# Token tiles kept in SBUF for the in-projection, and the sample tile's attention with queries as the moving operand

## The edit

- The nine token tiles are loaded once, turned, squared and summed on the chip (ACT, DVE, PE) for their norm, scaled by POOL in place, and stay in SBUF (two in h and y, seven in the pool) for all in-projection groups. The scratch copy in DRAM, its 42 loads and the loads for the statistics go.
- w_in has four slots for its first four slices and two afterwards; w_in, w_out and w_q are laid out by the host so that a partition reads one stretch. The query weights come by single sides of 512 KB, through five slots for the sample tile and three for prompt tile 0. z is staged in two buffers instead of four, and two PSUM banks instead of four.
- Sample attention and retention: before, the queries (or weights) of a stream lay in a block of zeros (own4), and eight matmuls of 128 rows added up into one result. Now the cache or the state is the stationary operand and the 16 queries of a stream the moving one, which gives the result turned; it is copied and turned back by a transpose, or added by a product with the identity.
- The sample's new states are summed in a thread of their own (the steps of AT_STATE). s0 and the state output hold the zero blocks, 2 MB each way.
- The sample tile's rows: DVE adds rows 3 to 123 (121 of 128) instead of 0 to 123; its gathers use six ring slots instead of seven. G0 goes from 214 to 170, the front of prompt tile 0 has a table of its own (AT_FIRST), and the z groups are spread over steps G0 + 2 to G0 + 115.

```diff
...
 RING = 7
+RING_FIRST = 6
...
-G0 = 214
+G0 = 170
...
+SLOT = [n % RING_FIRST if n < CHOSEN else (n - CHOSEN) % RING for n in range(STEPS_ALL)]
...
 AT_SAMPLE = dict(
-    load=8, rope=(23, 24, 25, 26), rota=34, qkT=47, qkT_copy=(49, 50), sc=52, sw1=54, scT=54, sw0=62, qTd=52,
-    sm=(62, 63, 70, 71), mx=73, exp=74, pT=(78, 79, 80, 81), pT_copy=(83, 84), st=94, o=85, oa=95,
-    S=94, gn=(96, 99, 102), gstd=103, ret=(112, 115), cat=122, catT=124, catT_copy=125, y=126, y_per=3, x_load=90,
-    x1=141, ms=142, rstd=145, h=145, hT=148, hT_copy=149, q=150, cand=190, sc16=191, width=198, exp_gate=199,
-    rank=202, pick=((201, 202, 203), (205, 206, 207)), gate=210)
+    rope=(20, 21, 22, 23), rota=31, qkT=27, qaT=35, qkT_copy=(29, 37), qTd=33, swT=41, swT_copy=49, sc=48, sw1=51, scT=51,
+    sw0=54, oTr=57, oTr_copy=62, sm=(54, 55, 57, 58), mx=60, exp=61, pT=(63, 64, 65, 66), pT_copy=(68, 69), o=71,
+    oTa=73, oTa_copy=78, gn=(75, 76, 77), gstd=79, oa=80, ret=(80, 81), cat=83, catT=87, catT_copy=88, y=90, y_per=3,
+    x_load=66, x1=102, ms=103, rstd=105, h=106, hT=107, hT_copy=108, q=110, q_per=2, wide=0, cand=148, sc16=149, sc_per=1,
+    width=151, exp_gate=154, rank=156, pick=((153, 154, 155), (157, 158, 159)), gate=162)
...
+AT_VALUES = (79, 79, 87, 87, 93, 93, 104, 104)
+AT_STATE = (84, 85, 89, 89, 101, 101, 104, 105)
+AT_STATE_SUM = (87, 87, 93, 93, 104, 104, 110, 110)
...
-Z_SLOTS = (((8, 11), (15, 18), (22, 25), (29, 31), (33, 36), (40, 43))
-           + ((48, 69), (70, 138), (140, 142), (180, 182), (184, 187), (190, 193))
-           + ((197, 200), (204, 208))
-           + tuple((G0 + 3 * i, G0 + 3 * i + 1) for i in range(40)))
+Z_SLOTS = (((9, 11), (14, 17), (19, 21), (24, 25), (29, 32), (36, 38))
+           + ((67, 144), (145, 146), (147, 148), (149, 150), (151, 152), (153, 154))
+           + tuple((G0 + 2 + 11 * i // 4, G0 + 3 + 11 * i // 4) for i in range(42)))
...
+W_SLOT = (0, 1, 2, 3) + (0, 1) * 7
...
+Q_SLOT = tuple(i % 5 for i in range(SIDES)) + tuple(i % 3 for i in range(SIDES))
...
 def on_dve(n):
     j, k = divmod(n, CHOSEN)
     if j == 0:
-        return k < 124
+        return k > 2 and k < 124
...
-        w_q = pool[:, :].rearrange("p (k n) -> p k n", k=KC)
-        w_slots = [pool[:, i * 4096:(i + 1) * 4096] for i in range(2)]
-        q_slots = [pool[:, 8192 + i * 2048:8192 + (i + 1) * 2048].rearrange("p (k n) -> p k n", k=KC) for i in range(2)]
-        hT_slots = [pool[:, 12288 + i * 1024:12288 + (i + 1) * 1024].rearrange("p (k t) -> p k t", k=KC) for i in range(2)]
-        q_first = [ring[:, i:i + 2048].rearrange("p (k n) -> p k n", k=KC) for i in (12288, 0, 7168, 9216)]
-        z_out = [pool[:, 14336 + i * 512:14336 + (i + 1) * 512] for i in range(4)]
+        w_q = pool[:, :].rearrange("p (s k n) -> p s k n", s=SIDES, k=KC)
+        tokens = [pool[:, i * 1024:(i + 1) * 1024].rearrange("p (k t) -> p k t", k=KC) for i in range(TILES - 2)]
+        w_slots = [pool[:, 7168:11264], pool[:, 11264:15360], ring[:, 8192:12288], ring[:, 0:4096]]
+        q_slots = [pool[:, 15360:16384]] + [ring[:, i:i + 1024] for i in (12288, 13312, 9216, 10240)]
...
-        kcT = ring[:, 0:2048].rearrange("p (k b w) -> p k b w", k=KV, b=STREAMS)
-        vc = ring[:, 2048:3072].rearrange("p (b e) -> p b e", b=STREAMS)
-        S0 = ring[:, 3072:7168].rearrange("p (q b e) -> p q b e", q=PAIRS, b=STREAMS)
-        own4 = ring[:, 7168:11264].rearrange("p (q b t) -> p q b t", q=PAIRS, b=STREAMS)
-        vm = [ring[:, 11264 + i * 512:11264 + (i + 1) * 512].rearrange("p (b e) -> p b e", b=STREAMS) for i in range(2)]
+        S0 = ring[:, 0:4096].rearrange("p (q b e) -> p q b e", q=PAIRS, b=STREAMS)
+        kcT = ring[:, 4096:6144].rearrange("p (k b w) -> p k b w", k=KV, b=STREAMS)
+        vc = ring[:, 6144:8192].rearrange("p (b g n) -> p b g n", b=STREAMS, g=KV)
+        vm = [ring[:, 8192 + i * 512:8192 + (i + 1) * 512].rearrange("p (b e) -> p b e", b=STREAMS) for i in range(2)]
+        turned = ring[:, 11264:12288]
+        oTr = turned[:, 0:512]
+        oTa = turned[:, 512:1024]
...
+        tokens = [t[:, :].rearrange("p (k t) -> p k t", k=KC) for t in (h, y)] + tokens
+        squares = [x[:, :], w_out[:, 0, :]]
+        z_out = [gain_final[:, i * 512:(i + 1) * 512] for i in range(2)]
...
-                for u in range(2):
-                    yield 0
-                    eng.wait_ge(xT_loaded[u], 16)
-                    eng.tensor_tensor(hT_slots[u], hT_slots[u], spread(gainT[:, :], 2, P), ALU.mult).then_inc(hTm_ready, 1)
+                for u in range(TILES):
+                    yield 30 if u else 0
+                    eng.wait_ge(squared, u + 1)
+                    eng.tensor_tensor(tokens[u], tokens[u], spread(gainT[:, :], 2, P), ALU.mult).then_inc(tokens_ready, 1)
...
-                    g = Z_FIRST_OF_X[u]
-                    i = Z_GROUPS[g][2] - 2
-                    yield max(Z_SLOTS[g][0] - 8, Z_SLOTS[Z_LAST_OF_X[u - 2]][1] + 1)
-                    eng.wait_ge(z_psum, Z_LAST_OF_X[u - 2] + 1)
-                    eng.wait_ge(hTm_stored[i % 2], 16 * (i // 2 + 1))
-                    eng.dma_start(hT_slots[u % 2], dr["hTm"][i]).then_inc(xT_loaded[u % 2], 16)
...
+            def constants():
+                yield 19
+                eng.dma_start(kcT, dr["kcT"]).then_inc(kcT_loaded, 16)
+                eng.dma_start(vc, dr["vc2"]).then_inc(sample_loaded, 16)
+                yield 20
+                for u in range(1, TILES):
+                    eng.dma_start(tokens[u], dr["xT"][ORDER[u]]).then_inc(xT_loaded[u], 16)
+                yield 28
+                eng.wait_ge(z_psum, 4)
+                eng.dma_start(S0, dr["s0"]).then_inc(sample_loaded, 16)
+                yield 44
+                eng.dma_start(gain_ffn[:, :], dr["norm_ffn"].partition_broadcast(P)).then_inc(gain_ffn_loaded, 16)
+                eng.dma_start(keys[:, :, :], dr["keysT"]).then_inc(keys_loaded, 16)
+                yield 66
+                eng.wait_ge(reduced, TILES - 1)
+                eng.dma_start(w_out[:, :, :], dr["w_out"]).then_inc(w_out_loaded, 16)
...
+            def token_sums():
+                for u in range(TILES):
+                    yield (7, 53, 53, 56, 56, 56, 56, 67, 67)[u]
+                    if u == 0:
+                        eng.wait_ge(squared, 1)
+                        for k in range(KC):
+                            mm = eng.matmul(bank(3)[:, 0:1], squares[0][:, k * P:(k + 1) * P], ones[:, :], start=(k == 0),
+                                            stop=(k == KC - 1))
+                    else:
+                        eng.wait_ge(reduced, u)
+                        mm = eng.matmul(bank(3)[:, u:u + 1], diag[u % 2][:, :], ones[:, :], start=True, stop=True)
+                    mm.then_inc(ss_psum, 1)
...
-                            if u < 2:
-                                eng.wait_ge(hTm_ready, u + 1)
-                            else:
-                                eng.wait_ge(xT_loaded[u % 2], 16 * (u // 2 + 1))
-                            if g >= 4:
-                                eng.wait_ge(z_ready, g - 3)
+                            eng.wait_ge(w_slice_loaded[W_SLOT[i]], 16 * W_TIMES[i])
+                            eng.wait_ge(tokens_ready, j + 1)
+                            if g >= 2:
+                                eng.wait_ge(z_ready, g - 1)
                         for k in range(half * KC // 2, (half + 1) * KC // 2):
-                            mm = eng.matmul(bank(g % 4)[:, 0:w], hT_slots[u % 2][:, k, :], rows[:, k, :],
+                            mm = eng.matmul(bank(g % 2)[:, 0:w], tokens[j][:, k, :], rows[:, k, :],
...
+            def states():
+
+                for hh in range(HEADS):
+                    yield AT_STATE[hh]
+                    q = hh // 2
+                    eng.wait_ge(vm_ready, hh + 1)
+                    if hh == 0:
+                        eng.wait_ge(oTa_ready, 2)
+                    if hh >= 2:
+                        eng.wait_ge(S_ready, hh - 1)
+                    eng.matmul(bank(2 + hh % 2), kd[:, q * P:(q + 1) * P], vm[hh % 2].rearrange("p b e -> p (b e)"),
+                               start=True, stop=True).then_inc(st_psum, 1)
...
+                    yield at(j, "swT")
+                    eng.wait_ge(qkT_ready, 4)
+                    eng.wait_ge(kcT_loaded, 16)
+                    for r in range(2):
+                        half = slice(64 * r, 64 * r + 64)
+                        out = bank(6 + r).rearrange("p (q t) -> p q t", q=PAIRS)
+                        for g in range(KV):
+                            for b in range(STREAMS):
+                                own = slice(DEC * b, DEC * (b + 1))
+                                mm = eng.matmul(out[:, 2 * g:2 * g + 2, own], kcT[half, g, b, :],
+                                                qaT[half, 2 * g:2 * g + 2, own], start=True, stop=True)
+                    mm.then_inc(swT_psum, 1)
...
```

(121 more changed lines are left out.)

415 lines of the change are left out of this document (175 added, 240 removed).

## What the kernel has to compute

```python
z = rmsnorm(x) @ w_in                                   # 1024 -> 2816
ret = retention(q, k, v, state)                         # 8 heads of 64; sample: one state per stream
att = sink_attention(qa, [cache_k, ka], [cache_v, va])  # window 128; sample: one cache per stream
x = x + concat(silu(g) * groupnorm(ret), att) @ w_out
h = rmsnorm(x)
q = (h @ w_q).reshape(T, 8, 2, 128)                     # 16 sides
s = einsum('tpsd,psnd->tpsn', q, keys)                  # 128 keys a side
# top 16 of each side, top 16 of their sums: 16 experts x 8 heads = 128 rows a token
act = gelu(einsum('td,tpkd->tpk', h, u_tab[eidx]))
x = x + einsum('tpk,tpkd->td', softmax(score) * act, v_tab[eidx])
y = rmsnorm(x)
```

## Where the time went without the edit

| what | value |
|---|---|
| time, median of 3 runs | 3450.23 us (3449.23 to 3464.35) |
| profiled execution, its own time | 3455.48 us, span 3453.7 us |
| first gather starts (the trace's answer for the gather's line) | 265.0 us |
| gathers issued from there to 760 us (sum of five windows) | 130 |
| DMA moved | 1352.16 MB, mean 392 GB/s |
| of it the gathers' queue | 1208.03 MB |
| PE / DVE / ACT / POOL busy | 81% / 66% / 37% / 41% of the span |
| granted TensorE clock, mean | 0.945 |

### Profiler output for the unedited kernel

The page is one execution under the profiler, slowest core; times in us unless marked ns, Lnnn a source line. Parts: engine busy times, 40 slices in busy tenths (PEclk is TensorE's granted clock), DMA queues, the critical chain, the costliest instruction groups (busy, mean ns, idle before and its releaser), DMA issues.

```text
span 3453.7 us, 30135 instructions
## 1 busy us (share of the span) xinstructions
PE 2784.1 (81%) x9042; PEld 1399.9 (41%) x9042; DVE 2274.4 (66%) x5216; ACT 1287.6 (37%) x3794; POOL 1426.3 (41%) x1180
## 2 busy tenths in 40 slices
PE   5797768744897889788878887988798888977777
PEld 2663325422462345244524442454345334622222
DVE  0247656794677667766876787678667866775544
ACT  2113311132434443444345334433444444343333
POOL 1103332242464346435534554455345444643332
PEclk8899889877999999999999999999999999999999
DMA  9659989898999999999999999999999999999998
GB/s 317 236 187 385 363 352 378 343 389 326 416 421 419 411 409 421 416 408 413 421 416 396 421 421 412 396 421 421 418 398 421 417 415 406 421 421 421 421 422 343
DMA packets 240244, 1352.16 MB, mean 392 GB/s; under 512 B 31168, under 2 KB 54336, under 8 KB 91328
## 3 DMA queue, kind: packets, MB, share of 16 engines
q0 software_dynamic: 165888, 1208.03, 85.0%
q1 hardware_dynamic: 67120, 132.10, 10.5%
q10 hardware_dynamic: 7072, 10.10, 0.9%
HBM read 1328.78 MB, written 22.28 MB: 391 GB/s over the span
## 4 chain that ended last, share of the span: by engine, by line
DMA 41%; PE 29%; DVE 11%; ACT 9%; issue 7%; SPq 2%; POOL 0%; ACTq 0%; DVEq 0%
DMA ring_sb<-uv,expert_sb 37%; PE psum L942 16%; PE psum L726 6%; DVE ring_sb L1433 5%; DVE y_sb L1468 4%; DMA pool_sb<-w_in 2%; PE psum L917 2%; ACT diag_sb L1075 2%; ACT weight_sb L1069 1%; DMA pool_sb<-w_q 1%; ACT L1067 1%; ACT weight_sb L1067 1%; ACT front_sb L1005 1%; SPq L691 1%; PE psum L872 1%
## 5 line engine op out<-in xcount | busy, mean ns | idle before, releaser
L942 PE MATMUL psum<-ring_sb,diag_sb 128*128 128x512 f32 x3716 | 1826.8, 625 | 472.3 <-ACT diag_sb L1075 471.6
L545 POOL DMA_INDIRECT ring_sb<-uv,expert_sb x1152 | 1399.7, 1215 | 1903.7 <-PE psum L942 1320.9
L1433 DVE SCALAR_TENSOR_TENSOR ring_sb<-ring_sb,h_sb 128x1024 f32<-128x1024 f32 x1152 | 1408.3, 1223 | 757.9 <-DMA ring_sb<-uv,expert_sb 747.7
L942 PEld LDWEIGHTS psum<-ring_sb,diag_sb 128*128 128x128 f32 x3716 | 667.6, 195 | 1426.0 <-ACT diag_sb L1075 822.9
L1067 ACT ACTIVATE weight_sb<-weight_sb 128x1 f32<-128x1 f32 x1152 | 232.5, 202 | 1617.1 <-DVE ring_sb L1433 1616.2
L726 PE MATMUL psum<-pool_sb 128*128 128x512 f32 (+1 forms) x864 | 376.8, 591 | 142.1 <-issue 88.3
L1075 ACT ACTIVATE diag_sb<-ident_sb,weight_sb 128x128 f32<-128x128 f32 x929 | 372.9, 401 | 72.5 <-PE psum L942 42.7
L1468 DVE SCALAR_TENSOR_TENSOR y_sb<-ring_sb,weight_sb,y_sb 128x1024 f32<-128x1024 f32 x214 | 274.6, 1283 | 159.3 <-ACT weight_sb L1069 159.3
L1069 ACT ACTIVATE weight_sb<-weight_sb,gate_sb 128x1 f32<-128x1 f32 x1152 | 339.2, 294 | 37.4
L917 PEld LDWEIGHTS psum<-front_sb,pool_sb 128*128 128x128 f32 x2176 | 278.7, 194 | 120.1 <-issue 94.3
L917 PE MATMUL psum<-front_sb,pool_sb 128*128 128x128 f32 x2176 | 282.2, 277 | 27.6 <-DMA pool_sb<-w_q 26.5
(11 more groups left out here) (161 smaller groups left out, 1422.9 us busy)
## 6 DMA issues: line engine op xcount, KB each, us to landing
pool_sb<-w_in SPq DMA_DIRECT2D x15, 2048.0 KB, 13.2
pool_sb<-hTm SPq DMA_DIRECT2D x42, 512.0 KB, 8.0
ring_sb<-uv,expert_sb POOLq DMA_INDIRECT x1152, 12.2
pool_sb<-w_q SPq DMA_DIRECT2D x12, 1024.0 KB, 11.5
front_sb<-z SPq DMA_DIRECT2D x8, 1408.0 KB, 10.7
z<-pool_sb SPq DMA_DIRECT2D x40, 256.0 KB, 9.6
pool_sb<-w_q SPq DMA_DIRECT2D x4, 2048.0 KB, 38.9
x_sb<-x SPq DMA_DIRECT2D x9, 512.0 KB, 8.3
```

The lines of the kernel that those rows point to most:

```text
L545: eng.indirect_dma_start(out=uv[n % RING], out_offset=None, in_=dr["uv"], in_offset=bass.IndirectOffsetOnAxis(ap=expert[:, j % 2, k:k + 1] ...
L942: mm = eng.matmul(bank(b + half), diag[d % DIAGS][:, :], uv[n % RING][:, D + half * BANK:D + (half + 1) * BANK], start=first, stop=last)
L1433: eng.scalar_tensor_tensor(out=u, in0=u, scalar=1.0, in1=h[:, :], op0=ALU.mult, op1=ALU.mult, accum_out=weight[:, k:k + 1]).then_inc(dot_r ...
```

## A guess before measuring

The prediction took the gathers, with DMA engines full, to bound most of the kernel. From 3450 us it took 90 ahead of the first gather and 35 behind it: 3325 us, range 3265 to 3390.

## On the chip

Faster: a run takes 3.8% less time than it did.

The changed kernel took 3322.27 us (median of 4 runs, 3321.32 to 3328.34) beside 3449.73 for the kernel before: a ratio of 0.9623, 95% interval 0.9606 to 0.964. That is 127 us less, at 3325 forecast. The profiled execution took 3321.59 us, its span is 3319.9. The total came out as forecast; its two halves did not, and their errors cancel. Mean granted clock went from 0.945 to 0.954, DMA traffic from 1352.16 to 1324.34 MB.

The account below looks back on a forecast made before the run.

Parts of the forecast that it names:

- the gathers bound the kernel: Most of the kernel: gathers bind it, 198 in 500 us between 900 and 1400 us, 2.5 us a row, DMA engines full.
- 90 us ahead of the first gather: Stretch before the first gather: it would start at about 175 us instead of 265.0, 90 us less.
- the start of the query projection: Ahead of the first gather: query projection at 110 to 120 us instead of 200, through prefetched slices and 16-column scores.
- the way from the query projection to the first gather: Last stretch before the first gather: 55 to 65 us, 65 before; second-pass groups leave, eleven query sides use five slots.
- 35 us behind the first gather: Sample tile's rows: 35 us less, from dropped token loads, partly taken back by six ring slots and two z buffers.
- the dropped bytes: Behind the first gather: 42 token loads of 512 KB go, 22 MB, 53 us at 417 GB/s while DMA is full.
- The strongest way to slower: Sample's rows at 4.8 us each, 128 us more, front end saving only 70: 3510 us; chance of slower 0.04.

## Looking back

### Why the total was right and its halves were not

**The main cause of the measured 127 us.** Two stretches in which PE or the DMA engines were kept waiting became shorter: by the two traces 46.6 us went ahead of the first gather and 87.2 behind it. Behind it the largest single part shown is the 42 reloads of 512 KB of token tiles that the change drops: with copies of that size put back alone (to DRAM, not to SBUF) the kernel took 3357.3 us, 35 more. With the reloads' waits, and w_in and the last w_q loads in 2 KB pieces as well, it took 3377.8, 56 more, and with the old step table for prompt tile 0 on top 3387.5, 65 more. Ahead of it, two w_in slots instead of four put the first gather 18 us back. Most of the rest there is one wait of PE, 27.05 us, for a slice that SyncE had issued late; that is read from the trace and no run puts it back.

The total met the forecast by luck: 43 us too many were counted ahead of the first gather and 52 too few behind it.

**That the gathers bound the kernel, and that only the front end and the sample's rows can move: right.** From 900 us on the DMA engines are full in both kernels (417 and 413 GB/s up to 1400 us).

**90 us ahead of the first gather: wrong, 46.6 measured.** Two of its terms failed.

The first is the start of the query projection. The prediction put it at 110 to 120 us, with products of 16 columns for a stream's 16 queries as a reason. It started at 142.4. From the last group of the sample's in-projection to the output projection the new kernel takes 121.0 - 53.5 = 67.5 us; the old one took 171.9 - 105.2 = 66.7 from the end of the group that held PE up. Turning the attention shortened nothing by the clock on the wall. Three things in the new trace say why:

- The products with cache and state are fewer (64, 64 and 32 instead of 128, 64 and 128), but none is shorter (last section).
- From 60 to 98 us PE had half its clock. Its 64 products with the states took 13.7 us, 214 ns each; in the old kernel 16 such products took 1.84 us, 115 ns each. By these rows half the clock cost them some 6 us (an estimate).
- The sums of the token tiles, new in this kernel, stand ahead of the sample's scores in DVE's order. They are on the chain:

```profile
71.84 1.90 DVE diag_sb L1179
...
81.91 1.91 DVE diag_sb L1179
```

Around them PE stands still, for 4.55 us before 74.92 and for 2.84 before 83.86. The prediction put nothing down for them. Neither the clock nor the sums were tried by a run.

What moved is when the attention begins. In the old kernel PE stood still, as its timeline says (start, us, what, idle before and releaser):

```profile
71.93 0.38 PE L746 MATMUL psum<-ident_sb,front_sb 128*128 128x128 f32 x2
99.36 5.80 PE L726 MATMUL psum<-pool_sb 128*128 128x512 f32 x8 [27.05 <-DMA pool_sb<-w_in]
```

That group belongs to prompt tile 0; the old table had it at step 48, ahead of the sample's scores in PE's order. (The prediction read the wait as 18.14 us, the time that the load took; PE's was 27.05.) SyncE issued its weights only at 81.18 us. Sixteen small stores stood before it in SyncE's order, and the first of these waited for the sample's in-projection to end:

```profile
58.30 0.33 SPq L595 DMA_DIRECT2D hTm<-x_sb  x1
72.94 0.36 SPq L631 DMA_DIRECT2D o_ks<-front_sb  x1
...
80.72 0.42 SPq L633 DMA_DIRECT2D o_vs<-front_sb  x1
81.18 0.43 SPq L565 DMA_DIRECT2D pool_sb<-w_in  x1
```

The slice's slot was free at some 63 us (an estimate: PE's half of the 15.71 us of two groups from 55.09 on). The new kernel has the slices prefetched, SyncE's next two w_in loads ahead of the stores, and the group at step 67. With two slots, w_in in pieces and the group at step 48, but w_in still issued ahead of the stores and the scores ahead of the group, PE did not wait for the group's weights, and the first gather came at 239.6 us instead of 218.4. The other 25 us to 265.0 were not tried singly.

The second is the way from the query projection to the first gather, put at 55 to 65 us and measured at 76.0 (65.1 before). ACT shows it:

```profile
193.74 0.69 ACT L1030 ACTIVATE gain_final_sb<-psum,x_rstd_sb 128x512 f32<-128x512 f32 x1 [6.85 <-PE psum L735]
201.81 0.47 ACT L1030 ACTIVATE gain_final_sb<-psum,x_rstd_sb 128x256 f32<-128x256 f32 x1 [7.38 <-DMA z<-gain_final_sb]
202.18 1.89 ACT L1112 CAST front_sb<-front_sb 128x2048 bf16<-128x2048 uint32 x1
...
209.83 0.69 ACT L1030 ACTIVATE gain_final_sb<-psum,x_rstd_sb 128x512 f32<-128x512 f32 x1 [4.14 <-PE psum L735]
210.42 1.89 ACT L1116 CAST front_sb<-front_sb 128x2048 bf16<-128x2048 uint32 x1
```

The routing of the sample tile needs the two casts, L1112 and L1116; DVE waits 10.4 us for the first and 3.4 for the second. In ACT's order they stand behind copies of the in-projection groups of prompt tile 0. ACT waits there for PE to compute these groups and, for 7.38 us, for a store out of one of the two staging buffers. PE itself waited for w_in only 0.42 and 3.99 us. The prediction took it as a gain that these groups leave the query projection; they were laid where ACT holds the routing up with them. No run moves them.

**35 us behind the first gather: the right direction, a term mis-sized, 87.2 measured.** The prediction priced the dropped bytes at 53 us and took 18 off for stretches in which the DMA engines are not full, the shorter ring and the two z buffers. The bytes measured 35 alone. What it put at nothing are the waits and the other loads. With w_in in 2 KB pieces the kernel took 3333.0 us, 11 more, and with bytes, waits and pieces together 56 more.

The largest waits can be read from the old trace. Among the sample's rows PE stood still before groups of the in-projection for which the profile names no releaser, once for 22.29 us:

```profile
369.19 3.75 PE L726 MATMUL psum<-pool_sb 128*128 128x512 f32 x4 [22.29 <-issue]
```

Set beside the landing times of the reloaded tiles, the four longest of these stops have one:

| reload issued | lands after | at | PE had stood still | and goes on at |
|---|---|---|---|---|
| 274.04 us | 20.8 us | 294.84 | 13.11 us | 294.95 |
| 336.68 | 32.4 | 369.08 | 22.29 | 369.19 |
| 421.15 | 28.9 | 450.05 | 15.96 | 450.12 |
| 491.54 | 29.0 | 520.54 | 18.49 | 520.60 |

Each time PE goes on within 0.12 us of a landing. The median reload lands after 8.0 us, these four after 20.8 to 32.4; the second and third were issued 6 us behind a 2 MB load of w_in that took 34.7 and 31.2 us itself. The four stops are 70 us of PE's time. PE also waited 26.5 us for query weights, and in the new kernel for neither.

Such a stop reaches the gathers through ACT's order: the copy of z out of PSUM waits for PE, ACT's weights of the gathered rows wait behind it, DVE waits for weights (117.5 us between 265 and 760 us, 29.2 in the new kernel between 216 and 640), and the ring's slots come free late. The runs did not bring these late landings back. With the waits on small loads alone the kernel took 3336.7 us, 14 more, and none of those loads landed later than 13.9 us after its issue; with full copies, waits and pieces together the latest took 19.3 us, with the old table on top 20.4. The late landings may be where the missing us are; no run shows it.

**The strongest way to slower (six ring slots and two z buffers, 4.8 us a row): did not happen.** The sample's rows take 422 / 128 = 3.3 us each, 3.8 before. ACT does wait 42.5 us for z stores there, so the buffers are tight, but more was gained than that.

**Open:** 19 to 25 us behind the first gather and 25 ahead of it are not pinned by a run. The late landings, the place of the z groups, the split of the rows between DVE and PE, PE's clock in the attention, and the sums on the chip in place of the statistics loads were not tried.

### What to carry to other kernels

In a kernel whose engines work in program order, ask of every wait what else stands behind it in the queue: by the old trace sixteen small stores kept a weight load from being issued, and the load kept PE from an attention that did not need it. Where the profile names no releaser for a stop, set its end beside the landing times of the loads that the program waits for at that place. A median landing time hides the few late ones that stop an engine: 8.0 us here, and 32.4 where PE stood still for 22 us. Price dropped traffic by what is full at the time, and expect less than its full price where the DMA engines have gaps. Before counting narrower matmuls as a gain, read from a row of the same shape whether the instruction gets shorter and at which clock it runs.

### What was not expected of the hardware

TensorE's clock fell while PE was busy throughout. In the changed kernel (window, length, busy us and number of PE, weight loads, DVE, ACT and POOL, then granted clock, DMA share, GB/s):

```profile
50.00:55.00 5.00, 5.00 (x24) 2.81 (x22) 0.00 (x0) 1.43 (x2) 0.00 (x0) 1.00 1.02 430
55.00:60.00 5.00, 5.00 (x40) 5.00 (x39) 3.48 (x2) 3.49 (x4) 3.43 (x2) 0.74 1.01 429
60.00:65.00 5.00, 5.00 (x31) 4.78 (x30) 0.31 (x1) 2.07 (x2) 4.03 (x3) 0.50 0.98 415
...
84.00:98.00 14.00, 14.00 (x67) 14.00 (x67) 8.56 (x9) 6.38 (x19) 2.97 (x2) 0.50 0.31 113
```

The granted clock goes from 1.00 (2.4 GHz) to 0.50 (1.2 GHz) during the products with 32 columns and 64 rows, and stays there through a stretch with gaps (70 to 84 us, PE busy for 6.62) and 14 us of products with 16 columns. It is 1.00 again in the window from 104 us, after transposes and a group of 512 columns. In the old kernel's scores, with 158 instructions back to back, of 128 columns, it was 1.00:

```profile
105.00:122.00 17.00, 17.00 (x158) 16.91 (x158) 3.67 (x3) 0.00 (x0) 5.68 (x3) 1.00 0.61 201
```

The fall moves with the products: with two w_in slots the same score products started at 71.3 us, and the clock was 1.00 up to 74 and 0.50 from 77 us on. The products with 16 columns took 374 ns in all ten kernels that have them. That their width is the reason is not shown, as no run changes only the width. The Trainium skill, "TensorE: Matmul & The Clock Gate", section "What's actually happening", says that the gate goes by how busy PE has been recently; this trace shows that a PE with every microsecond booked as busy can still be granted half the clock.

Narrow products were not short either. The two shapes at these two clocks (min/median/max ns, first and last start):

```profile
L782 PE MATMUL psum<-front_sb,ring_sb x64: 272/273/399, 53.4 to 62.5; 64*128 64x32 f32 x64
...
L822 PE MATMUL psum<-front_sb,ring_sb x64: 374/374/374, 84.3 to 97.7; 128*128 128x16 f32 x64
```

In the kernel before:

```profile
L774 PE MATMUL psum<-ring_sb x128: 272/272/373, 106.6 to 122.0; 64*128 64x128 f32 x128
...
L816 PE MATMUL psum<-ring_sb x64: 275/275/422, 133.9 to 144.0; 128*128 128x128 f32 x64
```

32 columns take 273 ns where 128 took 272, and 16 columns at half clock 374 where 128 took 275 at full clock. What shrank is the number of score products, 64 instead of 128. Each has a weight load of its own, 188 to 192 ns at full clock and 333 ns at half. The Trainium skill, "TensorE: Matmul & The Clock Gate", section "LDWEIGHTS (loading the stationary operand)", says that this load goes by its 128 columns and not by the rows; the trace agrees, with 188 ns for 64 rows and 192 ns for 128.
